# Splitting two output projections by feature block: seven blocks beside the last head, the eighth behind it

### What is the reference?

```python
# layer 0: neighbourhood attention, 16 heads of 64; 512 latent and 256 context tokens
out_ctx = o_c.reshape(B, h_ctx.shape[1], D_MODEL) @ w_o
out_lat = o.transpose(1, 0, 2, 3, 4).reshape(B, T, D_MODEL) @ w_o
...
# layer 1: gated recurrent scan (HGRN2), 8 heads of 128; only the latent tokens go on
def readout(o, g):
    n = o.shape[1]
    return (rms_norm(o, norm_g).reshape(B, n, D_MODEL) * jax.nn.silu(g)) @ w_o
...
x_lat = x_lat + g1 * out_lat
x_lat = x_lat + g2 * swiglu(rms_norm(x_lat, norm2_g[i]) * (1 + sc2) + sh2, ffn_w_in[i], ffn_w_out[i])
if not last:
    x_ctx = x_ctx + cg1 * out_ctx
    x_ctx = x_ctx + cg2 * swiglu(rms_norm(x_ctx, norm2_g[i]) * (1 + csc2) + csh2, ffn_w_in[i], ffn_w_out[i])
```

### What was edited?

Each output projection becomes eight pieces of seven chunks (input blocks 0 to 6), placed in the plan beside the last head's mixer, and one further piece that holds input block 7 of all eight outputs. The casts of blocks 0 to 6 are placed ahead of the first of them, and the cast of block 7 behind the mixer. Every output is added to the residual twice, once from each pass; the squares are taken after the second. The ticks over which the last mixer's steps are shared out go from none to 40 in layer 0 (its 32 steps), and from 28 to 48 in layer 1 (its 34 steps).

```diff
+    def project(self, which):
+        W, layer = (self.io["na_o"], 0) if which == 0 else (self.io["hg_o"], 1)
+
+        def first(m):
+            if m == 0:
+                self.preload()
+                self.flush()
+                for k in range(KC - 1):
+                    self.ev("to_h", which, k)
+            self.piece(W[m, :, 0:(KC - 1) * P], KC - 1, "hc" if which == 0 else "h", ("res", m, layer, 2, None),
+                       gate=("to_h", which) if m == 0 else None)
+
+        return [lambda m=m: first(m) for m in range(KC)]
+
+    def project_last(self, which, s):
+        W = self.io["na_o"] if which == 0 else self.io["hg_o"]
+        self.preload()
+        self.flush()
+        self.ev("to_h", which, KC - 1)
+        n = len(self.pieces)
+        self.pieces.append(Piece(W[:, :, (KC - 1) * P:KC * P].rearrange("m p c -> p m c"), KC, "hc" if which == 0 else "h", ("last", which), None))
+        self.preload()
+        for m in range(KC):
+            self.ev("last", which, m, n)
+            self.feed(s, m)
+        self.preload()
...
-        self.interleave([self.na_pieces(i) for i in range(KC)], [(self.na_mixer(i), 32) for i in range(KC)], 3 * (KC - 1))
-        self.preload(2)
-        for k in range(KC):
-            self.ev("to_h", 0, k)
-        for m in range(KC):
-            self.piece(io["na_o"][m], KC, "hc", ("res", m, 0, 2, 1), gate=("to_h", 0) if m == 0 else None)
-        self.flush()
-        self.preload(2)
+        self.interleave([self.na_pieces(i) for i in range(KC)], [(self.na_mixer(i), 32) for i in range(KC)], 3 * (KC - 1),
+                        tail=self.project(0), tail_chunks=40)
+        self.project_last(0, 1)
...
-                        tail_chunks=4 * (KC - 1), after=2)
-        self.preload(2)
-        for k in range(KC):
-            self.ev("to_h", 1, k)
-        for m in range(KC):
-            self.piece(io["hg_o"][m], KC, "h", ("res", m, 1, 2, 3), gate=("to_h", 1) if m == 0 else None)
-        self.flush()
-        self.preload(2)
+                        tail=self.project(1), tail_chunks=2 * (KC - 1) + 34, after=2)
+        self.project_last(1, 3)
...
+                elif kind == "last":
+                    _, which, m, n = ev
+                    a, b = w_hi[n % 2][:, m * P:(m + 1) * P], w_lo[n % 2][:, m * P:(m + 1) * P]
+                    if m == 0:
+                        e.wait_ge(s_lo, n + 1)
+                        e.wait_ge(s_tl, 2 * KC if which == 0 else 3 * KC)
+                    h, l = HhL[:, KC - 1, :], HlL[:, KC - 1, :]
+                    out = bank(ev, 0)[:, :]
+                    e.matmul(out, a, h, start=True, stop=False)
+                    e.matmul(out, a, l, start=False, stop=False)
+                    done = e.matmul(out, b, h, start=False, stop=True)
+                    if which == 0:
+                        h, l = HhC[:, KC - 1, :], HlC[:, KC - 1, :]
+                        out = bank(ev, 1)[:, 0:CTX]
+                        e.matmul(out, a, h, start=True, stop=False)
+                        e.matmul(out, a, l, start=False, stop=False)
+                        done = e.matmul(out, b, h, start=False, stop=True)
+                    done.then_inc(s_last if m < KC - 1 else s_mm, 1)
...
                 elif kind == "to_h":
                     _, which, k = ev
+                    if k == 0:
+                        e.wait_ge(s_mm, to_h_from[which])
...
+                elif kind == "last":
+                    _, which, m, n = ev
+                    layer = which
+                    e.wait_ge(s_mod, mod_nth[(layer, 2)])
+                    e.wait_ge(*((s_last, (KC - 1) * which + m + 1) if m < KC - 1 else (s_mm, n + 1)))
+                    e.wait_ge(*lat_free[by_epi[("res", m, layer, 2, None)]])
+                    e.scalar_tensor_tensor(XL[:, m, :], mix_bank[(ev, 0)][:, :], mod[layer][:, 2, m, 0:1], XL[:, m, :],
+                                           ALU.mult, ALU.add).then_inc(s_ll, 1)
+                    if which == 0:
+                        e.wait_ge(*ctx_free[by_epi[("res", m, layer, 2, None)]])
+                        e.scalar_tensor_tensor(XC[:, m, :], mix_bank[(ev, 1)][:, 0:CTX], mod[layer][:, 2, m, 1:2], XC[:, m, :],
+                                               ALU.mult, ALU.add).then_inc(s_lc, 1)
```

More of the change, by code:

```diff
@@ L69, in __init__ @@
         self.src, self.kn, self.rhs, self.epi, self.gate = src, kn, rhs, epi, gate
-        self.ctx = rhs in ("hc", "uc")
+        self.ctx = rhs in ("hc", "uc") and epi[0] != "last"
 class Schedule:
@@ L585, in build @@
         s_th, s_tl = sem("s_o_high"), sem("s_o_low")
+        s_last, s_ll, s_lc = sem("s_last_bank"), sem("s_last_lat"), sem("s_last_ctx")
         s_uh, s_ul = sem("s_u_high"), sem("s_u_low")
@@ L616, in build @@
         by_epi = {p.epi: n for n, p in enumerate(pieces)}
+        for n, p in enumerate(pieces):
+            if p.epi[0] == "last":
+                lat_free[n] = lat_free[n - 2]
+        to_h_from = {p.gate[1]: n for n, p in enumerate(pieces) if p.gate is not None and p.gate[0] == "to_h"}
         raw_use, raw_before, lines = {}, {}, []
@@ L656, in build, with res_done @@
                 n_part += KC * (2 if HAS_CTX[ev[1]] else 1)
-        RES_OF = {1: (0, 2), 2: (0, 5), 3: (1, 2), 4: (1, 5), 5: (2, 2), 6: (3, 2)}
+        RES_OF = {2: (0, 5), 4: (1, 5), 5: (2, 2), 6: (3, 2)}
+        def res_done(s, k):
+            if s == 1:
+                return s_lc, k + 1
+            if s == 3:
+                return s_ll, KC + k + 1
+            return (ctx_free if HAS_CTX[s] else lat_free)[by_epi[("res", k, *RES_OF[s], s)]]
         s_nmask, s_panel = sem("s_na_mask"), [sem("s_panel0"), sem("s_panel1")]
@@ L697, in mix_uses @@
                 return []
+            if kind == "last":
+                return [(s_ll, v), (s_lc, v)] if ev[1] == 0 else [(s_ll, v)]
             if kind == "shift":
@@ L824, in _ @@
                     free_raw(ev)
-                    e.dma_start(raw[slot][:, 0:p.kn * P], p.src).then_inc(s_raw[slot], 16)
+                    dst = raw[slot][:, 0:p.kn * P]
+                    if p.epi[0] == "last":
+                        dst = dst.rearrange("p (m c) -> p m c", c=P)
+                    e.dma_start(dst, p.src).then_inc(s_raw[slot], 16)
                 elif kind == "ada":
@@ L1190, in _ @@
                     else:
-                        n = by_epi[("res", k, *RES_OF[s], s)]
-                        e.wait_ge(*(ctx_free if HAS_CTX[s] else lat_free)[n])
+                        e.wait_ge(*res_done(s, k))
                     if k >= 3:
```

### Where does the old version spend its time?

One profiled execution on the slowest core, in us unless ns is written; L12 is line 12 of the kernel. 1 busy time (PEld: TensorE's weight loads), 2 busy tenths in 40 slices (PEclk: granted clock), 3 DMA queues, 4 the chain that ended last, 5 costly groups with the idle time before them and its releaser, 6 DMA issues.

```text
span 3616.1 us, 42857 instructions
## 1 busy us (share of the span) xinstructions
PE 3336.0 (92%) x17064; PEld 2767.9 (77%) x17064; DVE 1741.0 (48%) x2602; ACT 1273.7 (35%) x1965; POOL 393.6 (11%) x400
## 2 busy tenths in 40 slices
PE   3888878999998989897999999999989999999898
PEld 3777757888887778786788878887768788877686
DVE  3666667755533576765533333443333333434333
ACT  2444443212123455554322233333332333333322
POOL 1011101000001253533000000002100000011000
PEclk7999989999999999998999999999999999999999
DMA  5222213665621211111233232212213222222132
GB/s 174 85 68 69 62 46 111 194 196 192 193 86 47 69 42 47 43 46 41 91 97 96 89 100 73 73 59 94 73 61 98 96 76 76 70 82 76 53 96 85
DMA packets 107974, 318.75 MB, mean 88 GB/s; under 512 B 28160, under 2 KB 29568, under 8 KB 107264
## 3 DMA queue, kind: packets, MB, share of 16 engines
q1 hardware_dynamic: 107776, 316.00, 28.0%
HBM read 313.86 MB, written 2.10 MB: 87 GB/s over the span
## 4 chain that ended last, share of the span: by engine, by line
PE 80%; DVE 7%; ACT 6%; issue 3%; POOL 3%; DMA 1%; SPq 0%; DVEq 0%; ACTq 0%
PE bank L913 20%; PE bank L915 20%; PE bank L914 20%; PE bank L918 3%; PE bank L920 3%; PE bank L919 3%; PE bank L1107 1%; DVE tmp L1559 1%; PE bank L1126 1%; PE bank L1136 1%; ACT hg_f L1165 1%; PE bank L1008 1%; ACT L1164 1%; PE bank L981 1%; POOL hg_d L1993 1%
## 5 line engine op out<-in xcount | busy, mean ns | idle before, releaser
L913 PE MATMUL bank<-h_high_lat,w_high 128*128 128x512 f32 x2752 | 1137.3, 413 | 66.1 <-DVE h_low_ctx L1565 34.6
L914 PE MATMUL bank<-h_low_lat,w_high 128*128 128x512 f32 x2752 | 1084.4, 394 | 0.0
L915 PE MATMUL bank<-h_high_lat,w_low 128*128 128x512 f32 x2752 | 1084.3, 394 | 0.0
L1513 DVE TENSOR_TENSOR w_low<-w_raw,w_high 128x1024 fp32r<-128x1024 f32 (+2 forms) x440 | 533.8, 1214 | 1124.0 <-ACT w_high L1184 1122.8
L1184 ACT CAST w_high<-w_raw 128x1024 fp32r<-128x1024 f32 (+2 forms) x440 | 450.5, 1025 | 1341.4 <-PE bank L915 867.4
L913 PEld LDWEIGHTS bank<-h_high_lat,w_high 128*128 128x128 f32 x2752 | 524.1, 190 | 173.8 <-issue 63.6
L915 PEld LDWEIGHTS bank<-h_high_lat,w_low 128*128 128x128 f32 x2752 | 523.2, 190 | 113.1
L914 PEld LDWEIGHTS bank<-h_low_lat,w_high 128*128 128x128 f32 x2752 | 525.5, 191 | 79.3 <-issue 8.0
L1525 DVE SCALAR_TENSOR_TENSOR ada_product<-w_raw,c_rows 128x1024 f32<-128x1024 f32 x192 | 246.1, 1282 | 66.7 <-DMA w_raw<-in_ada_w_dram 55.9
L1950 POOL TENSOR_TENSOR rstd<-rstd,square 128x512 f32<-128x512 f32 (+1 forms) x42 | 64.8, 1544 | 1502.6 <-ACT square L1165 1502.2
L918 PE MATMUL bank<-h_high_ctx,w_high 128*128 128x256 f32 x800 | 225.9, 282 | 0.0
(11 more groups left out here) (244 smaller groups left out, 4293.4 us busy)
## 6 DMA issues: line engine op xcount, KB each, us to landing
w_raw<-in_w_in_dram SPq DMA_DIRECT2D x176, 512.0 KB, 3.5
w_raw<-in_ada_w_dram SPq DMA_DIRECT2D x88, 512.0 KB, 3.7
w_raw<-in_ffn_in_dram SPq DMA_DIRECT2D x88, 512.0 KB, 3.6
w_raw<-in_w_ada_dram SPq DMA_DIRECT2D x48, 512.0 KB, 4.5
w_raw<-in_hg_in_dram SPq DMA_DIRECT2D x40, 512.0 KB, 3.6
w_raw<-in_ffn_out_dram SPq DMA_DIRECT2D x32, 512.0 KB, 3.6
w_raw<-in_qkv_dram SPq DMA_DIRECT2D x24, 512.0 KB, 3.6
w_raw<-in_proj_ret_dram SPq DMA_DIRECT2D x16, 512.0 KB, 3.5
```

Of the source, the lines that this page charges most:

```text
L913: e.matmul(lat_b, a, h[:, k, :], start=start, stop=False)
L914: e.matmul(lat_b, a, l[:, k, :], start=False, stop=False)
L915: done = e.matmul(lat_b, b, h[:, k, :], start=False, stop=stop)
L1513: e.tensor_tensor(w_lo[n % 2][:, 0:w], raw[slot][:, 0:w], w_hi[n % 2][:, 0:w].bitcast(F32), ALU.subtract).then_inc(s_lo, 1)
```

### How long did it take before?

| | |
|---|---|
| time, median of 3 (lowest to highest) | 3615.83 us (3615.3 to 3619.23) |
| time of the profiled execution | 3617.91 us |
| span of the profile | 3616.1 us |
| TensorE matmuls busy | 3336.0 us, 92% |
| VectorE / ScalarE / GpSimd busy | 48% / 35% / 11% |
| TensorE on the chain that ended last | 80% |
| one chunk of a piece with context, 533.74 to 534.78 us | 1.04 us |
| one chunk without context, 1681.01 to 1681.70 us | 0.69 us |
| context residual, VectorE L1589, at 594.71 us | 0.40 us |
| GpSimd L1950, sum of squares over 768 tokens, from 548.69 us | 1.85 us |
| first to last `o_lat` copy, 150.7 to 517.9 us over seven periods | 52.5 us a head |

### Faster or slower?

About level: a run takes 0.31% less time than it did.

The changed kernel takes 3605.3 us (median of 7 runs, 3603.68 to 3607.11), against 3615.83 us (median of 7, 3615.08 to 3619.23) before: 10.5 us less. The ratio of the runs is 0.9969, with a 95% interval of 0.9958 to 0.998. It is faster, by less than half of the 24 us that were forecast.

The account below looks back on a forecast made before the run. TensorE bounds the kernel except where a last mixer runs nearly alone. 12 us gained in layer 0 (115 to 103) and 12 us in layer 1 (95.8 to 84), in all 24 us: 3592 us, range 3579 to 3606 us.

Parts of the forecast that it names:

- TensorE bounds the kernel but for the last mixers: Both layers: TensorE sets the time except where a last mixer runs nearly alone, 46 us in layer 0.
- 58 us of chunks: Layer 0, pieces beside the last mixer: 56 chunks, out of 64 chunks of 1.04 us, 67 us in all.
- 21 us of mixer: Layer 0: the last mixer's own TensorE work at full clock, about 21 us.
- a 3 us drain: Layer 0: a drain of 3 us before the first casts.
- 6 us of waits: Layer 0: waits of the interleaved mixer, 6 us, about what a middle head's 52.5 us leave over.
- a 2 us last cast: Layer 0: the last cast, behind the residual of the eighth piece, 2 us.
- The second pass costs 4 us more than its matmuls in layer 0 and 3 us in layer 1: End of each projection: layer 0's pass paced by VectorE and six GpSimd sums, 4 us extra; layer 1's pass 3 us.
- the wait of 7.44 us goes: Layer 1: the wait of the scan's first transposes inside the last input piece, 7.44 us, disappears as they come after it.
- 12 us of waits in the scan: Layer 1: some 12 us of waits, the scan's GpSimd and ScalarE chain of about 50 us having little more room.
- 12 us forecast: Layer 1's whole stretch: 95.8 us before, 84 us after, 12 us gained.
- 2 us of drain: Layer 1: a drain of 2 us in the sum for its stretch after the change.
- Slower, at 3625 us: Both layers: mixer steps delayed by seven blocks of casts on ScalarE and VectorE hold TensorE up; 3625 us; slower 0.02.

### Why the direction was right and the size was twice too large

**What sets the outcome.** The change fills the holes that the last mixers left in TensorE's work, and in layer 0 pays nearly all of it back, with GpSimd's sums of squares and with waits for VectorE. With layer 1's half of the change alone the kernel took 3602.86 us against 3616.96 us, 14.1 us less; with layer 0's half alone 3618.09 us, no difference. Layer 0 gained nothing for two reasons. First, its second pass gives out eight finished outputs some 1.1 us apart, and six sums of 1.85 us each have to run on GpSimd between their squares and the norm's statistics. Second, the last attention head's short VectorE steps queue behind the work of the output pieces. With the sums over 32 columns in both layers the changed kernel took 3592.22 us, 13.1 us less than its 3605.3 us; with the modulation products over 32 columns beside layer 0's pieces 3596.78 us, 8.5 us less; with both 3586.85 us. The same two cuts in the kernel before left it at 3616.96 us against 3617.67 us: there this work was hidden. In the traces layer 0's stretch, from the end of the mixer before the last one to the feed-forward, takes 126.3 us before, 125.9 us with the change and 110.9 us with the change and both cuts; the two costs are as large as what the filled hole gave.

**TensorE bounds the kernel but for the last mixers; filling those holes makes it faster.** Right. From 479 to 525 us TensorE's busy time went from 26.61 to 43.08 us and the clock from 0.80 to 1.00.

**Layer 0: 58 us of chunks, 21 us of mixer, a 3 us drain, 6 us of waits and a 2 us last cast.** This is the first step that missed. The forecast for the pieces beside the head comes to 90 us; it took 96.4 us, from 479.6 us, where the last matmuls of the mixer before it end (478.54 plus 1.09 us), to the second pass at 576.03 us. The drain was 1.93 us, the last cast 2.29 us and the mixer's matmuls 20.0 us, close to the forecast or below it. Two terms were too small: the 56 chunks took 63.4 us in place of 58, and the waits 8.8 us in place of 6. A chunk took 1.04 us only between two others; next to matmuls of the mixer it mostly took 1.12 to 1.29 us, and one of them, just after the longest wait, 2.22 us at a granted clock of 0.50. A middle head before the change (427 to 479 us) shows 24 chunks in 27.6 us, 1.15 us each, so what was left over there grows with the number of chunks. As to the waits, a boundary between two output pieces brings two residuals (0.74 and 0.47 us) onto VectorE, where that of a query or key piece of a middle head leaves the latent result to ScalarE and gives VectorE a copy of 0.42 us; and the last mixer met one boundary at a bad moment. The 0.37 us copy that TensorE needed stood behind 4.5 us of weights, residuals and modulation products; TensorE waited 5.18 us there and 2.45 us at another boundary, and the clock of the 51 us with the longer wait was 0.90. The products cut short shrank these two waits by 4.1 us, and the stretch by 7.0 us. PSUM — Partial Sum Buffer, section "Engine vs sequencer instructions", of the Trainium skill says that the queues of ScalarE, VectorE and GpSimd are strictly first in, first out. The trace agrees: the matmuls whose result the copy takes had ended at 538.8 us, VectorE idled until 541.37 us, and the short copy still came behind all that stood ahead of it, at 546.67 us. That the copy would go earlier with the products planned elsewhere, at no other cost, was not tried.

**The second pass costs 4 us more than its matmuls in layer 0 and 3 us in layer 1.** This is the second step that missed, and in layer 0 the larger miss by a little, 6.8 us against 6.2 us. From its first matmul to the feed-forward's it took 28.4 us in layer 0. Its matmuls are 8.3 us of this (8 chunks of 1.04 us), and before, the same path from the last residual took 9.35 us (593.96 to 603.31), so the pass cost 10.8 us extra, not 4. With layer 0's half of the change alone it took 26.2 us, 8.5 us extra, as its first chunks and part of the statistics found the higher clock. In layer 1 it took 19.1 us, of which 5.5 us are matmuls and 7.2 us the old path (1722.56 to 1729.73): 6.4 us extra, not 3. I had the durations, 1.85 us a sum, and set six of them against the eight matmul chunks as if they began together; but the first sum began only when two outputs had been added and squared, here 6.0 us into the pass, and all six (11.3 us) then followed without a break. The statistics' matmuls behind that idle ran at a granted clock of 0.50, the lower of the two levels (1.2 GHz): 5.7 us for both sets in layer 0 against 3.0 us before, at 1.00. With the sums short the pass took 19.0 us and 13.0 us. GPSIMD Engine Reference, section "Engine selection", of the Trainium skill puts additions of two tensors on VectorE, since GpSimd is about twice as slow at them. The trace bears it out at 128x512: 8.05 us for six sums on GpSimd, 1.34 us each, against 0.68 us for a subtraction of two tensors on VectorE.

**Layer 1: the wait of 7.44 us goes, since its transposes come after that piece; 12 us of waits in the scan.** The sum was near (12 us forecast, 14.1 us measured), but by luck: its terms were wrong in opposite directions. The wait did not go: it became a wait of 6.22 us at the first output piece, where 2 us of drain had been forecast. ScalarE has the scan's work in its queue until 1632.8 us and only then makes the high parts that this piece needs, and VectorE has the scan's products until 1635.2 us and only then makes the first low part, which ends the wait. The second pass cost 3.4 us more than forecast, as said above. The scan's own waits, on the other hand, were small once its 34 steps were spread over 48 ticks: from 1636.41 us to the last cast they come to 2.7 us in place of 12, none longer than 0.77 us, where before there were waits of 2.29, 2.37, 1.51, 1.61 and 1.54 us. TensorE was busy 56.69 of the 61 us from 1636 us, at a clock of 0.96.

**Slower, at 3625 us, if the mixer's steps held TensorE up at each tick.** This was given little chance, and the whole kernel did not go that way. In layer 0 its mechanism was the real one, though: steps delayed in a VectorE queue held up TensorE. The two long waits came from the weights, residuals and modulation products of the piece boundaries, and not from the seven blocks of casts that I had named.

### What carries over to other kernels?

A split by the contraction makes all outputs final in one short burst, so everything that was done once per output (residual, square, sum) has to be priced as a burst on its own engine, from when its first input is ready, and not as a share of the stage. Before putting pieces beside a chain of short dependent steps, add up what one piece boundary places on each in-order queue, 4.5 us here, and compare it with how long TensorE can go on without the chain's next result. The burst alone does not tell the layers apart: layer 1's sums of 1.34 us came against outputs 0.68 us apart, its second pass cost 6.4 us extra against 10.8 us, and it still gained 14.1 us. What it had besides was a scan without a boundary wait above 0.8 us, where layer 0 had one of 5.18 us.

### What did the runs show of the hardware?

TensorE's waits cost more than their own length here. With the modulation products cut short its waits in layer 0's stretch came to 4.0 us in place of 8.8 us, and the stretch became 7.0 us shorter, not 4.8; the granted clock of its second half was 0.96 in place of 0.90. Behind 7.10 us of idle the first four statistics matmuls took 2.90 us at a granted clock of 0.50; behind 1.69 us of idle, with the sums cut short, 1.53 us at 1.00.

GpSimd's time for an addition follows its columns: 1.81 to 1.86 us at 768 columns, 1.34 us at 512 (six in 8.05 us), 0.25 us at 32, each on 128 partitions.
